# A fused decoder layer: first MLP turn with plain up and seven-product down, and a reordered closing norm

**Profiler page.** The page is one execution under the profiler, slowest core; times in us unless marked ns, Lnnn a source line. Parts: engine busy times, 40 slices in busy tenths (PEclk is TensorE's granted clock), DMA queues, the critical chain, the costliest instruction groups (busy, mean ns, idle before and its releaser), DMA issues.

```text
span 1489.6 us, 20639 instructions
## 1 busy us (share of the span) xinstructions
PE 1466.8 (98%) x7019; PEld 1210.4 (81%) x7019; DVE 971.7 (65%) x1911; ACT 518.9 (35%) x1003; POOL 519.7 (35%) x349
## 2 busy tenths in 40 slices
PE   9999999999999999999999999999999999999995
PEld 8887888888888888888888888888888888888884
DVE  6898665552367627676623797685857676767678
ACT  7422322300122212241101332544445444445455
POOL 4000001246333242003433002373737464646556
PEclk9999999999999999999999999999999999999998
DMA  7224534273211111013552001333333333333333
GB/s 222 96 93 137 143 103 128 81 254 107 63 45 43 31 42 57 15 43 113 184 191 71 1 29 50 101 105 113 108 111 102 109 113 107 111 111 107 113 110 137
DMA packets 150934, 149.04 MB, mean 100 GB/s; under 512 B 19104, under 2 KB 109904, under 8 KB 150864
## 3 DMA queue, kind: packets, MB, share of 16 engines
q1 hardware_dynamic: 118048, 107.00, 23.1%
q10 hardware_dynamic: 32816, 41.12, 8.5%
HBM read 126.58 MB, written 21.50 MB: 99 GB/s over the span
## 4 chain that ended last, share of the span: by engine, by line
PE 91%; DVE 5%; ACT 1%; issue 1%; ACTq 1%; DMA 0%; POOL 0%; DVEq 0%
PE acc L817 20%; PE acc L819 20%; PE acc L818 20%; PE aux L817 9%; PE aux L818 8%; PE aux L819 8%; PE aux L1099 1%; PE aux L1092 1%; PE aux L1102 1%; PE aux L982 1%; PE aux L976 0%; PE aux L1087 0%; PE aux L1108 0%; PE aux L1182 0%; DVE w_lo L2064 0%
## 5 line engine op out<-in xcount | busy, mean ns | idle before, releaser
L817 PE MATMUL acc<-z_hi,w_hi 128*128 128x512 f32 x448 | 177.2, 396 | 0.6 <-DVE z_lo L1893 0.6
L819 PE MATMUL acc<-z_hi,w_lo 128*128 128x512 f32 x448 | 174.6, 390 | 0.0
L818 PE MATMUL acc<-z_lo,w_hi 128*128 128x512 f32 x448 | 174.5, 390 | 0.0
L817 PE MATMUL acc<-w_hi,z_hi 128*128 128x512 f32 x384 | 164.4, 428 | 0.0
L819 PE MATMUL acc<-w_hi,z_lo 128*128 128x512 f32 x384 | 150.5, 392 | 0.0
L818 PE MATMUL acc<-w_lo,z_hi 128*128 128x512 f32 x384 | 149.6, 390 | 0.0
L677 POOL CAST w_hi<-stage 128x1024 fp32r<-128x1024 f32 x22 | 28.0, 1271 | 346.1 <-PE acc L819 291.7
L664 POOL TENSOR_SCALAR stage<-stage,nm 128x512 f32<-128x512 f32 x48 | 78.4, 1644 | 168.9 <-PE acc L819 87.3
L785 POOL TENSOR_TENSOR t_raw<-t_raw,p_a 128x512 f32<-128x512 f32 x28 | 38.5, 1375 | 248.7 <-DMA p_a<-in_w_up 155.8
L817 PEld LDWEIGHTS acc<-z_hi,w_hi 128*128 128x128 f32 x448 | 84.1, 188 | 19.9 <-issue 1.5
L819 PEld LDWEIGHTS acc<-z_hi,w_lo 128*128 128x128 f32 x448 | 84.1, 188 | 17.8
(11 more groups left out here) (417 smaller groups left out, 3871.6 us busy)
## 6 DMA issues: line engine op xcount, KB each, us to landing
stage<-in_w_in SPq DMA_DIRECT2D x28, 512.0 KB, 4.9
p_a<-in_w_up SPq DMA_DIRECT2D x56, 256.0 KB, 2.8
p_a<-in_w_down SPq DMA_DIRECT2D x56, 256.0 KB, 2.7
gate_dram<-gate_t ACTq DMA_DIRECT2D x32, 256.0 KB, 2.1
p_b<-in_w_up SPq DMA_DIRECT2D x28, 256.0 KB, 2.7
p_b<-in_w_down SPq DMA_DIRECT2D x28, 256.0 KB, 2.6
x_in<-in_x SPq DMA_DIRECT2D x8, 512.0 KB, 6.5
stage<-in_w_in SPq DMA_DIRECT2D x32, 128.0 KB, 2.3
```

Source lines behind the costliest of these rows:

```text
L817: nc.tensor.matmul(out, s_hi, m_hi_, start=first, stop=False, skip_group_check=partial)
L818: nc.tensor.matmul(out, s_hi, m_lo_, start=False, stop=False, skip_group_check=partial)
L819: return nc.tensor.matmul(out, s_lo, m_hi_, start=False, stop=last, skip_group_check=partial)
```

**Timings so far.**

| what | value |
|---|---|
| median of 3 runs (lowest to highest) | 1489.59 us (1489.36 to 1492.01) |
| profiled execution, its own time | 1491.61 us |
| its span in the trace | 1489.6 us |
| mean granted PE clock | 0.996 |
| PE busy | 1466.8 us, 98%, 7019 matmuls |
| DVE busy | 971.7 us, 65% |
| ACT busy | 518.9 us, 35% |
| POOL busy | 519.7 us, 35% |
| chain that ended last | PE 91%, DVE 5%, ACT 1%, issue 1%, ACTq 1% |
| DMA | 149.04 MB, mean 100 GB/s |

**Reference program.**

```python
D_MODEL = SEQ = 1024; D_FF = 4096; EPS = 1e-6          # float32 throughout, DEPTH = 1
h = x
for l in range(DEPTH):
    ...                                                # norm, projections, two branches, gates
    h = h + merged @ w_out[l]
    z = rmsnorm(h, norm_mlp[l])
    h = h + jnp.square(jax.nn.relu(z @ w_up[l])) @ w_down[l]
return rmsnorm(h, norm_final)
```

**Change tried.**

- The two plain blocks become one more window (eight in all). Its up product stays plain (`first_block`: eight tiles of 24 matmuls, 512 features); its down product is the seven-product form of the other windows.
- The weights of that plain up come as eight half-K pieces through the ring's slots (`FIRST_SLOT`), one slot being used twice; ACT casts them, POOL makes the low parts. Relu and square of that turn are both on ACT.
- The sums of z, their casts and low parts are formed during that turn.
- In the last window four squares of rows move ahead of, and between, the last casts of hidden pieces (`square_f` in steps 24 and 25). The other four rows are squared in halves, left and right.
- In `last_rows`, row additions stand inside the root chain of the second pair; the third and fourth chains run after the last addition.
- POOL's closing multiplications wait for `h_ready` of the last hidden piece; POOL takes six rows in place of seven, DVE two rows in four half operations in place of one row in two. ACT scales all its rows after the last square.

```diff
-N_PLAIN = 2
-N_WIN = (FF - N_PLAIN * FB) // WB
+N_WIN = FF // WB
...
+FIRST_SLOT = (0, 1, 2, 3, 4, 5, 3, 6)
+FIRST_ORDER = (0, 1, 2, 3, 4, 5, 7, 6)
... # SP
+            sp.wait_ge(out_ready, OUT_MLP + 4)
+            load_first(6)
+            sp.wait_ge(first_used, 3)
+            load_piece(18, 0)
+            sp.wait_ge(out_ready, OUT_MLP + 7)
+            load_piece(19, 0)
+            sp.wait_ge(first_used, 4)
+            load_piece(17, 0)
+            sp.wait_ge(out_ready, OUT_MLP + 8)
+            load_piece(20, 0)
...
-            for p, c in enumerate(DOWN_ORDER[:-1]):
-                if p == NCH - 2:
-                    sp.wait_ge(f_done, 1)
-                    sp.dma_start(out_rows[:, DOWN_ORDER[-1], 0:HALF], h_res[:, DOWN_ORDER[-1], 0:HALF])\
-                      .then_inc(stored, 16)
+            for p in range(4):
                 sp.wait_ge(f_scaled, p + 1)
-                sp.dma_start(out_rows[:, c, :], h_res[:, c, :]).then_inc(stored, 16)
+                sp.dma_start(out_rows[:, 4 + p, :], h_res[:, 4 + p, :]).then_inc(stored, 16)
+            sp.wait_ge(f_done, 2)
+            sp.dma_start(out_rows[:, 2, :], h_res[:, 2, :]).then_inc(stored, 16)
+            sp.wait_ge(f_done, 4)
+            sp.dma_start(out_rows[:, 3, :], h_res[:, 3, :]).then_inc(stored, 16)
... # POOL
             pool.wait_ge(nf_in, 16)
-            for p, c in enumerate(DOWN_ORDER[:-1]):
+            pool.wait_ge(h_ready, 14 * N_WIN)
+            for p in range(4):
                 pool.wait_ge(f_ss, p + 1)
-                nc.gpsimd.tensor_tensor(h_res[:, c, :], h_res[:, c, :], nf[:], ALU.mult).then_inc(f_done_pool, 1)
+                nc.gpsimd.tensor_tensor(h_res[:, 4 + p, :], h_res[:, 4 + p, :], nf[:], ALU.mult).then_inc(f_done_pool, 1)
+            for i in range(2):
+                pool.wait_ge(f_ss, 5 + i)
+                nc.gpsimd.tensor_tensor(h_res[:, i, :], h_res[:, i, :], nf[:], ALU.mult).then_inc(f_done_pool, 1)
... # PE
+            def first_block(s):
                 for half in range(2):
                     for q in range(FT):
...
+                        for kh in range(2):
+                            i = 4 * s + 2 * q + kh
+                            if half == 0:
+                                pe.wait_ge(first_ready, FIRST_ORDER.index(i) + 1)
+                            hi, lo = [w.rearrange("p (k c) -> p k c", k=KH) for w in first_piece(i)[:2]]
+                            for k in range(KH):
...
+                                mm = three((acc, aux)[s][:, n % 4, :], hi[:, k, :], lo[:, k, :],
...
-            for f in range(N_PLAIN):
-                plain_block(f)
-            win_block(0, True)
-            with pe.Fori(1, N_WIN - 1) as g:
+            first_block(0)
+            first_block(1)
+            down_block(0, False, True)
+            win_block(1, True)
+            with pe.Fori(2, N_WIN - 1) as g:
                 win_block(g, False)
... # ACT
+            def first_square(n):
+                half, q, s = n // 2 % 2, n % 2, n // 4
+                place = quarter(2 * half + q, s)
+                act.wait_ge(out_ready, OUT_MLP + n + 1)
+                nc.scalar.activation(place, (acc, aux)[s][:, n % 4, :], ACT.Relu).then_inc(out_free, 1)
+                act.wait_ge(out_free, OUT_MLP + n + 1)
+                nc.scalar.activation(place, place, ACT.Square).then_inc(squared, 1)
...
+                    if s == 24 and not more:
+                        square_f(0)
+                        square_f(1)
+                    if s == 25 and not more:
+                        square_f(2)
                     if 15 <= s <= 25:
                         hidden_hi(s - 12)
+                    if s == 25 and not more:
+                        square_f(3)
...
-            for p in range(4):
-                square_f(p)
-            scale_f(0)
-            scale_f(1)
-            square_f(4)
-            square_f(5)
-            scale_f(2)
-            scale_f(3)
-            square_f(6)
-            square_half(0)
-            square_half(1)
-            scale_f(4)
-            scale_f(5)
-            scale_f(6)
+            for i in range(4):
+                square_left(i)
+            for i in range(4):
+                square_right(i)
+            for p in range(6):
+                scale_f(p)
+                if p >= 4:
+                    act.wait_ge(f_scaled, p + 1)
+                    act.dma_start(out_rows[:, p - 4, :], h_res[:, p - 4, :]).then_inc(stored, 16)
... # DVE
                 add_pair(5, 1)
-                root_means(0)
-                root_rest(0)
+                means(0)
+                root_head(0)
+                root_step(0, 0)
+                root_step(0, 1)
+                root_step(0, 2)
                 add_row(0)
...
+                means(1)
+                root_head(1)
                 add_row(1)
-                root_rest(1)
+                root_step(1, 0)
+                root_step(1, 1)
                 add_row(2)
...
+                root_step(1, 2)
+                dve.wait_ge(f_half, 4)
+                for i in range(4):
+                    ins = V.tensor_scalar(left[:, i:i + 1], left[:, i:i + 1], -0.5 / D, -0.5 * EPS, ALU.mult, ALU.add)
+                ins.then_inc(f_half, 1)
                 add_row(3)
-                root_rest(2)
...
+                for u in (2, 3):
+                    means(u)
+                    root_head(u)
+                    for step in range(3):
+                        root_step(u, step)
...
+                for i in (2, 3):
+                    for j in range(2):
+                        hs = slice(j * HALF, (j + 1) * HALF)
+                        V.scalar_tensor_tensor(out=h_res[:, i, hs], in0=h_res[:, i, hs], scalar=rs2[:, 4 + i:5 + i],
+                                               in1=nf[:, hs], op0=ALU.mult, op1=ALU.mult).then_inc(f_done, 1)
```

More of the change, by code:

```diff
@@ L245, in build @@
                 p_c = sb("p_c", [P, 2, HALF], F32, q)
[L246 to L250, removed]
+            sb("z2_pad", [P, 3 * FT * SEQ], F32, r)
             zb = sb("zb", [P, 2, D], F32, r)
@@ L497, in released @@
             if r < UP_PIECES:
-                eng.wait_ge(prod, g * UP_PIECES + (UP_PIECES * turn + r + 1))
+                eng.wait_ge(prod, g * UP_PIECES + (UP_PIECES * (turn - 1) + r + 1))
             elif chain_of(r) == 0:
@@ L628, in load_piece @@
                 sp.dma_start(raw_of(piece_raw(p)), src).then_inc(ring_in[p % RING], 16)
-            sp.wait_ge(lo_done, SP_HID + 4 * N_PLAIN)
-            sp.wait_ge(out_ready, OUT_MLP + PLAIN_OUT * (N_PLAIN - 1) + 4)
-            for p in range(4):
[L633 to L639, removed]
+            sp.wait_ge(out_ready, OUT_OUT + 8)
+            for i in range(4):
+                load_first(i)
+            sp.wait_ge(w_ready, LD_MLP)
+            for i in range(4, 6):
+                load_first(i)
+            sp.wait_ge(z2_turned, 16)
+            load_first(7)
+            sp.wait_ge(first_used, 1)
+            load_piece(14, 0)
+            sp.wait_ge(out_ready, OUT_MLP + 3)
+            load_piece(15, 0)
+            sp.wait_ge(first_used, 2)
+            load_piece(16, 0)
+            sp.wait_ge(out_ready, OUT_MLP + 4)
[8 more added lines that the diff above has]
+            load_piece(20, 0)
+            for p in range(UP_PIECES + RING, PIECES + RING):
+                load_piece(p, 0, p - RING)
+            with sp.Fori(1, N_WIN - 1) as g:
                 for p in range(RING, PIECES + RING):
@@ L739, in _, with first_lo, pieces @@
                         regular(n, gr + j, i, g_slot + (n - LD_PB) // 2, OUT_PB + 8 * (gr + j - GR_PB) - 8)
[L740 to L760, removed]
+            def first_lo(n):
+                pool.wait_ge(first_cast, n + 1)
+                hi, lo, raw_lo = first_piece(FIRST_ORDER[n])
+                nc.gpsimd.tensor_tensor(lo, raw_lo, hi.bitcast(F32), ALU.subtract).then_inc(first_ready, 1)
+            def pieces(t, g, more=True, least=0):
                 for p in range(t, t + 6):
-                    if p < 0 or (p >= PIECES and not more):
+                    if p < least or (p >= PIECES and not more):
                         continue
@@ L768, in pieces @@
                     if lo_at(p) == t and p % PIECES not in V_PIECES:
-                        pool.wait_ge(t_cast, g * PIECES + (p + 1))
+                        pool.wait_ge(t_cast, g * PIECES + (p + 1 - UP_PIECES))
                         nc.gpsimd.tensor_tensor(lo, src, hi.bitcast(F32), ALU.subtract).then_inc(t_ready, 1)
                 for p in range(t, t + 6):
-                    if p < 0 or (p >= PIECES and not more):
+                    if p < least or (p >= PIECES and not more):
                         continue
@@ L797, in pieces @@
                         ins.then_inc(t_summed, 1)
-            for s in range(-5, 0):
-                pieces(s, 0)
-            with pool.Fori(0, N_WIN - 1) as g:
+            for n in range(7):
+                first_lo(n)
```

(147 more changed lines are left out.)

273 lines of the change are left out of this document (83 added, 190 removed).

**Effect.** The edit hardly moved the run time (+0.32%).

| what | after |
|---|---|
| median of 7 runs (lowest to highest) | 1494.41 us (1494.07 to 1496.47) |
| kernel before, 7 runs beside it | 1489.76 us (1489.36 to 1492.01) |
| ratio to before, 95% interval | 1.0032, 1.0023 to 1.0042 |
| profiled execution, its own time / its span | 1496.08 us / 1494.3 us |
| PE busy | 1465.4 us, 98%, 6995 matmuls |

The kernel is slower by 4.65 us, although TensorE runs 24 matmuls fewer. The page of after says in its fourth part, the chain that ended last, where to look: VectorE's share is 14%, where it was 5%.

What follows compares the result with a forecast made beforehand. The prediction took TensorE to bound the MLP and VectorE the end behind the last window. From 1489.6 us it took 5.4 off, added 2.0 for the turn and 2.4 for the end: 1488.6, predicted as 1488.5 us, range 1485.2 to 1492.2.

Steps and rivals of the forecast that it cites:

- 24 matmuls fewer: MLP on TensorE: 384 matmuls of the two plain blocks become 192 up and 168 down, 5.4 us off the path.
- I expect about 2 us of it back inside the new turn: New first MLP turn: of the 5.4 us saved, 0.5 us lost at piece 6 and 1.5 us at the up-to-down change.
- the sum: Whole kernel: 1489.6 - 5.4 + 2.0 (new turn) + 2.4 (end) = 1488.6 us.
- The slot that is used twice: Plain up, piece 6: loadable only one 5.4 us tile before TensorE needs it; 0.5 us allowed.
- weight piece 17: Change from up to down: VectorE takes this late piece ahead of hidden piece 2 and falls behind; 1.5 us allowed.
- The end was forecast to cost 2.4 us: Closing norm: longer VectorE work, later scaling and stores, and squares ahead of the last casts together cost about 2.4 us.
- its stores end at 1491.9 us: End: eight row stores from 1481.4 us take until about 1491.4, and completion half a microsecond more.
- additions inside the root chains hid nothing: Closing norm: four root chains of 3.2 us stay in series on one engine, so additions inside them hide nothing.
- 1.7 forecast, with the small operations: VectorE at the end: two added half-row products, 1.4 us, and four small operations, about 0.3 us.
- The squares ahead of the last casts: Last window: squares placed before the final casts cost TensorE 0.4 us.
- VectorE did not run without a pause before: End of the kernel before: claimed VectorE runs without a pause from 1468.71 to 1485.96 us and bounds it.
- The strongest way to the other side: New turn starves TensorE at each early down piece, 6 us in place of 2, giving 1492.6 us; chance of slower 0.16.

**Why the prediction was wrong.**

It forecast 1488.5 us, a small gain, with 1485.2 to 1492.2 as the range; measured were 1494.41 us.

**The main cause of the outcome.** In the new turn VectorE is busy 95% of the time and delivers the hidden pieces late, and TensorE waits for them. With the new turn alone the kernel took 1492.22 us, 2.4 more than before, where 5.4 us fewer of matmuls should have made it faster. VectorE also forms the sums of z, the MLP's input, that the seven-product form needs; leaving 12 of these 20 operations out of the changed kernel, and nothing else, brought it from 1494.41 to 1490.57 us. The other part of the slowdown is the new closing norm: alone it took the kernel to 1492.27 us.

**The step that failed** is "I expect about 2 us of it back inside the new turn". It was 7.9 us: from the first MLP matmul to one and the same matmul of the next ordinary window the trace has 146.37 us after and 143.89 before, 2.5 more in place of the 3.4 less that the sum had. The sum named two places. The slot that is used twice made TensorE 0.4 us late (0.5 forecast). The down product's weight piece 17, which comes late and stands ahead of the hidden pieces (the split activations) in VectorE's order, is real too: with the 12 sums left out, TensorE still waited 1.6 us behind it (1.5 forecast with what followed). But with two hidden operations put ahead of it as well, the time stayed at 1490.6 us.

What the sum left out is VectorE's load ahead of that place. The kernel before formed the sums of z (20 operations of 1.2 us, 24 us, and eight low parts) in the pauses of two plain blocks, 89 us long, with VectorE 84% busy. The new turn was to be 5.4 us shorter and carries the same sums, and behind them the hidden pieces of a seven-product down. The hidden piece of the third product of the down half stood 4.6 us in front of VectorE after ScalarE had cast it. TensorE waited 2.0 us at that product and, behind 1.3 us of matmuls at half the clock, 1.0 at the next, then 0.5 to 0.7 at four later ones.

What filled VectorE was, by the trace, GpSimd's work beside it. GpSimd was busy 42 us in the turn in place of 12, with low parts and sums of weights, and VectorE's operations took longer where the two overlapped: five of the sums 2.2 us in place of 1.2, by an estimate about 16 us in all, where it was about 2 in the plain blocks. No run took GpSimd's work away, so how much of the 7.9 us this alone is worth stays open.

**How far it is shown.** Leaving the same 12 sums out of the kernel before changed nothing that could be told (ratio 0.9996, 0.9987 to 1.0006). So the 3.8 us that this took off the changed kernel belong to the new turn, where no plain block covers the sums any more. A new order alone did not help where it was tried: moving 3.4 us of low parts from ahead of the hidden pieces to behind the turn took the first wait away, left one of 2.1 us at the fourth down product and put one of 3.0 us at the start of the next window, and the kernel took 1496.08 us.

Some 4 us of the turn's losses are left with the sums out (by the times 4.1; by the stretch 4.8, as it is 143.28 us, 0.6 less than before, where 5.4 less was to be had). They were seen as waits behind weight piece 17 and behind casts and low parts in the down half; what would lift all of them was not found.

**What held, and where luck had a part.** TensorE runs 24 matmuls fewer, 5.4 us at 0.227 us each. The end was forecast to cost 2.4 us, and with the new end alone the kernel took 2.4 more. That the two agree so well is in part luck: the interval of that measurement is 1.2 to 4.0 us, the traces have 1.7 us from the last matmul to the end (16.35 before, 18.05 after), and the forecast's own terms do not add up to 2.4 (its stores end at 1491.9 us, 2.3 later, and 0.4 for the squares comes on top). The direction of its reasons held: additions inside the root chains hid nothing (a chain took 3.2 us before and after), VectorE's last part grew from 17.25 to 18.5 us (1.7 forecast, with the small operations), and the eight row stores ran together at about 415 GB/s, after ScalarE had scaled its first row at 1481.24 us. The squares ahead of the last casts, put down at 0.4 us, cost TensorE nothing: its wait for the last hidden piece was 0.76 us in both traces. And VectorE did not run without a pause before, as the prediction says; its fourth chain waited for ScalarE's last half square:

```profile
1481.21 0.21 DVE L2768 TENSOR_SCALAR rs_tmp<-ss,rs_tmp 128x1 f32<-128x1 f32 x1 [0.42 <-ACT h_junk L1864]
```

How the cost of the end divides between VectorE and the stores was read from traces, not tried.

The strongest way to the other side, as the prediction put it, was TensorE starved at the early down pieces by 6 us, 1492.6 us in all. That is what happened, by 7.9 us. It had a chance of 0.16, and the prediction has no term for the sums ahead of those pieces or for the overlap with GpSimd.

**What to carry to other kernels.**

When a change takes time from the engine that bounds a stage, add up what each other engine must do in that stage at the length it is to have: here VectorE was at 84% of 89 us before, and the stage was to be 84 us long. Count operations that will now run beside another engine's at the length that the trace shows for that, not at their length alone; here that was the difference between a VectorE with room and a full one. And where an engine is full, a new order of its work can move the wait and not remove it, as it did in the two orders tried here; less work on that engine did remove a part.

**What the runs showed of the hardware.**

- VectorE's and GpSimd's elementwise operations on SBUF were longer where they overlapped. A sum of 128x1024 with both operands in SBUF took 1.21 us alone and 2.22 us while GpSimd subtracted (at 864.82 and at 858.21 us in the trace of after); a hidden piece's low part of 128x512 took 0.68 us or 1.77 us; and GpSimd's subtraction of 128x512 1.3 or 1.8 us. The Trainium skill, "SBUF — State Buffer", section "SBUF: two separate sides", says that a VectorE operation with two SBUF inputs and a GpSimd operation that reads SBUF contend for a shared port pair, which one holds for a whole instruction while the other blocks. The trace agrees that they contend, with 1.0 us added to an operation of 1.2.
- TensorE's granted clock fell to its lower level, 1.2 in place of 2.4 GHz (matmuls 0.43 us apart in place of 0.23), for some matmuls after TensorE had resumed from a wait: in the full change behind 2.0 us of waiting, with the new turn alone behind two waits of 2.0 and 2.3 us, with the moved low parts behind one of 3.0 us. It did not after a wait of 2.1 us in the kernel with the moved low parts, nor after 1.6 us with the 12 sums left out. The cost is not the slow matmuls alone: in the full change a wait stood behind them, and it was 1.0 us where it was 2.3 without them.
- The time at which the first MLP matmul starts, ahead of the change, differed by up to 3 us between profiled executions (844.4 to 847.3 us), which is more than most of the effects sought. Lengths from one matmul to another inside a trace were the steadier measure: that stretch was 143.89 us in the kernel before, 143.88 with the new end alone and 143.66 in the kernel before without the 12 sums.
